# A 21-slab weight ring, 12 early slabs, six early gathers and warm-up matmuls in a two-layer decoder with expert retrieval

## What was changed

- The ring has 21 slabs instead of 16, and 12 instead of 8 slabs of pw1 are issued ahead of the wait for gather 62.
- Room for it: the gates are stored with 4 columns for each gather instead of 64; `wv` is a zeroed buffer of 124 columns with the 4 gated columns at column 60, and `value` reads a window of it that is shifted by the gather's place; `cat` lies in `q_heads`; the float32 remainders `rest` of the split of the token rows lie in gather buffer 6 and their source `h_three` in buffer 7.
- In the first step of each layer GpSimd issues gathers 0 to 5, then spreads the gates, and waits with gather 6 until the last part of the split is done. In the other steps the gates are spread after the third gather, as before.
- TensorE runs warm-up matmuls (256 columns, result unused) ahead of `value` at gathers 11 to 14 of layer 0's last step (1, 1, 1 and 2), one after the last `value`, and one after the transposes of layer 0's result.

```diff
 PARTS = 3
 
 GM_FIRST = 3
-RING = 16
+RING = 21
 PICK_AT = (0, 6)
-PW1_EARLY = 8
+PW1_EARLY = 12
 SUMMED = (0, 2, 1, 4, 3, 6, 5, 7)
 WARM_BEHIND = {5: 3, 6: 2}
 POOL_CHUNKS = (1, 3, 5)
 SLAB = 1024
 UV = 8
 WV = 4
+COLS = 4
+PAD = 60
+H_AT = 7
+REST_AT = 6
+WARM_AT_END = {11: 1, 12: 1, 13: 1, 14: 2}
 
 CONSTS = [("conv_cols", 5 * KC), ("lat_gain", QCH + KVCH), ("col_gain", 2), ("gm_bias", 4 * SLOT),
-          ("halo", 1), ("set_mask", 2 * SETS), ("group_sel", 2 * GROUPS), ("tok_mask", 4 + 2), ("v_gain", 4),
+          ("halo", 1), ("set_mask", 2 * SETS), ("group_sel", 2 * GROUPS), ("tok_mask", 4 + 4), ("v_gain", 4),
           ("rope_gain", 2 * ROPE), ("ident3", STACK), ("stack_sel", 2 * PARTS * STACK), ("causal", SEQ), ("gm_causal", NBLK * SLOT), ("taps", KC * TAPS)]
 CONST_AT = {}
 for _name, _n in CONSTS:
...
         sq_win = sb("sq_win", [P, KC, SLOT])
         sq_sum = sb("sq_sum", [P, SLOT])
         warm_rows = sb("warm_rows", [P, 256])
-        cat = sb("cat", [P, KC, SLOT])
         n_std = sb("n_std", [P, 2, OWN])
         tok_std = sb("tok_std", [P, 4])
         tok_r = sb("tok_r", [P, 4])
...
         q_scale = stat[:, 15, 8:12]
         x_std, x_r = stat[:, 14, 9:12], stat[:, 14, 12:15]
         q_heads = sb("q_heads", [P, LISTS * SLOTS[0]])
+        cat = q_heads[:, 0:KC * SLOT].rearrange("p (c k) -> p c k", k=SLOT)
         keys = sb("keys", [P, LISTS, NKEYS])
         block_out = sb("block_out", [P, 2, BLOCK])
         sel = [sb(f"sel{i}", [PARTS * STACK, STACK * TOPK * SIDE[i]], BF16) for i in range(2)]
         stack = [sb(f"stack{i}", [PARTS * STACK, D], BF16) for i in range(2)]
-        rest = [sb(f"rest{i}", [PARTS * STACK, D]) for i in range(2)]
         iota16 = sb("iota16", [P, TOPK])
         row_start = sb("row_start", [P, TOPK])
         row_step = sb("row_step", [P, TOPK - 1])
...
         NSTEP = sum(STEPS)
         idx = sb("idx", [P, NSTEP, GROUPS], I32)
         gate_t = sb("gate_t", [P, NSTEP, GROUPS])
-        gate_w = sb("gate_w", [P, 2, GROUPS * 64])
+        gate_w = sb("gate_w", [P, 2, GROUPS * COLS])
         dots = sb("dots", [P, NSTEP * GROUPS])
         acts = sb("acts", [P, NSTEP * GROUPS])
-        wv = sb("wv", [P, WV, 64])
+        wv = sb("wv", [P, WV, 2 * PAD + COLS])
         scratch = sb("scratch", [P, 2832])
         bank = [ctx.enter_context(nc.psum_tensor(f"bank{b}", [P, 512], F32)) for b in range(4)]
         wide = [ctx.enter_context(nc.psum_tensor(f"wide{b}", [P, 1024], F32)) for b in range(2)]
...
         conv_n = part(KC, OWN)
         conv_h = part(KC, OWN)
         y_tok = part(BLOCK)
-        h_three = part(2, KC, PARTS * STACK)
+        h_three = shaped(uv[H_AT][:, 0:2 * KC * PARTS * STACK], (2, KC, PARTS * STACK))
+        rest = [uv[REST_AT][0:PARTS * STACK, i * D:(i + 1) * D] for i in range(2)]
 
 
         part = carve(scratch, 2832)
...
             pool.memset(ones[:, :], 1.0)
             pool.memset(eps[:, :], EPS)
             pool.memset(warm[:, :], 1.0).then_inc(S("c_ones"), 1)
+            pool.memset(wv[:, :, :], 0.0).then_inc(S("wv_zero"), 1)
             pool.memset(ident[:, :], 0.0).then_inc(S("pool_step"), 1)
             pool.wait_ge(S("pool_step"), 1)
             pool.affine_select(out=ident[:, :], in_=ident[:, :], compare_op=ALU.not_equal, fill=1.0, base=0,
...
                                 conv_gained(pool, at)
                     for at in range(2 * len(POOL_CHUNKS) - 2, KC):
                         conv_gained(pool, at)
-
-                    pool.wait_ge(S("wv_ready"), GROUPS * STEPS[0])
-                pool.memset(gate_w[:, :, :], 0.0).then_inc(S("pool_step"), 1)
-                per = PER_GATHER[layer]
-                pool.wait_ge(S("pool_step"), 2 + layer)
                 for step in range(STEPS[layer]):
                     sg = STEPS[0] * layer + step
                     pool.wait_ge(S("idx_ready"), sg + 1)
...
                         if n >= UV:
 
                             pool.wait_ge(S("uv_used"), n - UV + 1)
+                        if step == 0 and m == REST_AT:
+
+                            pool.wait_ge(S(f"part{PARTS - 1}"), 2 + layer)
                         r = gather_rows(layer, q)
                         pool.indirect_dma_start(uv[n % UV][0:r, :], None, t[f"uv{layer}"],
                                                 bass.IndirectOffsetOnAxis(ap=idx[0:r, sg, q:q + 1], axis=0)
                                                 ).then_inc(S(f"uv_landed{n % UV}"), 16)
-                        if m == 2:
+                        if m == (2 if step else REST_AT - 1):
 
                             pool.wait_ge(S("gate_ready"), sg + 1)
-                            if step >= 2:
+                            if sg >= 2:
                                 pool.wait_ge(S("wv_ready"), GROUPS * (sg - 1))
-                            w = gate_w[:, sg % 2, :]
-                            pool.tensor_tensor(bass.AP(tensor=w.tensor, offset=w.offset, ap=[list(w.ap[0]), [64 + per, GROUPS], [1, per]]),
-                                               gate_t[:, sg, :].unsqueeze(2).broadcast_to([P, GROUPS, per]),
-                                               tok_mask[layer].unsqueeze(1).broadcast_to([P, GROUPS, per]),
+                            pool.tensor_tensor(gate_w[:, sg % 2, :].rearrange("p (q k) -> p q k", k=COLS),
+                                               gate_t[:, sg, :].unsqueeze(2).broadcast_to([P, GROUPS, COLS]),
+                                               tok_mask[layer].unsqueeze(1).broadcast_to([P, GROUPS, COLS]),
                                                ALU.mult).then_inc(S("gate_spread"), 1)
 
 
...
                                   start=True, stop=True)
                 a.then_inc(S("h_spread"), 1)
 
-            def value(n, first_one, last_one):
+            def value(n, q, first_one, last_one):
 
                 pe.wait_ge(S("wv_ready"), n + 1)
                 width = D * slots // P
+                at = PAD - PER_GATHER[layer] * q
                 for tile in range(P // slots):
-                    a = pe.matmul(bank[0][tile * slots:(tile + 1) * slots, 0:width], wv[:, n % WV, 0:slots],
+                    a = pe.matmul(bank[0][tile * slots:(tile + 1) * slots, 0:width], wv[:, n % WV, at:at + slots],
                                   uv[n % UV][:, D + width * tile:D + width * (tile + 1)], start=first_one, stop=last_one)
                 a.then_inc(S("uv_used"), 1)
 
...
                     nxt = work[m + 1] if m + 1 < GROUPS else gathers(layer, step + 1)[0] if step + 1 < STEPS[layer] else None
                     if nxt:
                         broadcast(*nxt)
-                    value(n, step == 0 and m == 0, nxt is None)
+                    if layer == 0 and step == STEPS[0] - 1 and m in WARM_AT_END:
+                        keep_warm(pe, WARM_AT_END[m], 1)
+                    value(n, q, step == 0 and m == 0, nxt is None)
+            if layer == 0:
+                keep_warm(pe, 1, 1)
 
             pe.wait_ge(S("y_out"), layer + 1)
             for c in range(D * slots // P // P):
                 a = pe.transpose(bank[2][:, c * P:(c + 1) * P], y_tok[:, c * P:(c + 1) * P], ident[:, :])
             a.then_inc(S("y_turned"), 1)
+            if layer == 0:
+                keep_warm(pe, 1, 1)
 
         @block.tensor
         def _(pe):
...
                     if n >= WV:
 
                         act.wait_ge(S("uv_used"), n - WV + 1)
-                    act.activation(wv[:, n % WV, 0:slots], gate_w[:, sg % 2, 64 * q:64 * q + slots], ACT.Copy,
+                    if n == 0:
+                        act.wait_ge(S("wv_zero"), 1)
+                    act.activation(wv[:, n % WV, PAD:PAD + COLS], gate_w[:, sg % 2, COLS * q:COLS * (q + 1)], ACT.Copy,
                                    scale=acts[:, n:n + 1]).then_inc(S("wv_ready"), 1)
             act.wait_ge(S("uv_used"), GROUPS * (STEPS[0] * layer + STEPS[layer]))
             width = D * slots // P
...
             slot, group = part % slots, part // slots
             masks.append(((slot % per)[:, None] == pair // side) & (group[:, None] == pair % side))
             sels.append((slot // per)[:, None] == _np.arange(GROUPS))
-            toks.append((part // (TOPK * side))[:, None] == _np.arange(per))
+            toks.append((part // (TOPK * side))[:, None] == _np.where(_np.arange(COLS) < per, _np.arange(COLS), -1))
         c["set_mask"] = _np.concatenate(masks, axis=1).astype(f32)
         c["group_sel"] = _np.concatenate(sels, axis=1).astype(f32)
         c["tok_mask"] = _np.concatenate(toks, axis=1).astype(f32)
```

More of the change, by code:

```diff
@@ L210, in build @@
         group_sel = shaped(const("group_sel"), (2, GROUPS))
-        tok_mask = [const("tok_mask")[:, 0:4], const("tok_mask")[:, 4:6]]
+        tok_mask = [const("tok_mask")[:, 0:4], const("tok_mask")[:, 4:8]]
         rope_gain = shaped(const("rope_gain"), (2, ROPE))
```

## The computation

```python
def rms_norm(x, g):
    xf = x.astype(jnp.float32)
    y = xf * lax.rsqrt(jnp.mean(xf * xf, axis=-1, keepdims=True) + EPS)
    return (y * g.astype(jnp.float32)).astype(x.dtype)
...
def conformer_conv(h, w_pw1, b_pw1, w_dw, b_dw, norm_gain, w_pw2, b_pw2):
    z = h @ w_pw1 + b_pw1
    a, g = jnp.split(z, 2, axis=-1)
    z = a * jax.nn.sigmoid(g)
    z = lax.conv_general_dilated(z, w_dw[:, None, :].astype(z.dtype), window_strides=(1,),
                                 padding=[(CONV_WIDTH - 1, 0)],
                                 dimension_numbers=('NWC', 'WIO', 'NWC'),
                                 feature_group_count=CONV_CH) + b_dw
    z = jax.nn.silu(rms_norm(z, norm_gain))
    return z @ w_pw2 + b_pw2

def peer_layer(h, w_q, sub_keys, expert_u, expert_v):
    B, S, D = h.shape
    hb = h.reshape((B * S) // PEER_BLOCK, PEER_BLOCK, D)

    def retrieve(xb):
        T = xb.shape[0]
        q = (xb @ w_q).reshape(T, PEER_HEADS, 2, PEER_HALF)
        s = jnp.einsum('thcd,chnd->thcn', q, sub_keys, preferred_element_type=jnp.float32)
        top_s, top_i = lax.top_k(s, PEER_TOPK)
        cand_s = top_s[..., 0, :, None] + top_s[..., 1, None, :]
        cand_i = top_i[..., 0, :, None] * PEER_N_KEYS + top_i[..., 1, None, :]
        best_s, best_pos = lax.top_k(cand_s.reshape(T, PEER_HEADS, PEER_TOPK * PEER_TOPK), PEER_TOPK)
        idx = jnp.take_along_axis(cand_i.reshape(T, PEER_HEADS, PEER_TOPK * PEER_TOPK), best_pos, axis=-1)
        gate = jax.nn.softmax(best_s, axis=-1).astype(xb.dtype)
        act = jax.nn.gelu(jnp.einsum('thkd,td->thk', expert_u[idx], xb))
        return jnp.einsum('thk,thkd->td', gate * act, expert_v[idx])

    return lax.map(retrieve, hb).reshape(B, S, D)
...
def reference(x, positions, ...):
    for layer in range(DEPTH):
        i = layer // 2
        if layer % 2 == 0:
            h = rms_norm(x, mix_norm_even[i])
            x = x + parallel_gmlp_mla(h, positions, w_in[i], ...)
        else:
            h = rms_norm(x, mix_norm_odd[i])
            x = x + conformer_conv(h, conv_w_pw1[i], ...)
        h = rms_norm(x, ffn_norm[layer])
        x = x + peer_layer(h, peer_w_q[layer], peer_sub_keys[layer], peer_u[layer], peer_v[layer])
    return x
```

## The kernel as it stood

| | |
|---|---|
| time, median of 3 runs | 476.6 us (475.56 to 477.32) |
| profiled execution | 479.43 us; span of its slowest core 477.6 us, of all cores 460.7 to 477.6 us |
| TensorE busy | 337.8 us (71%) |
| VectorE / ScalarE / GpSimd busy | 238.7 / 135.8 / 119.9 us |
| DMA | 146.36 MB, mean 306 GB/s over the span |
| chain that ended last | DMA 44% (gathers alone 40%), TensorE 27%, VectorE 17%, ScalarE 5%, GpSimd 3% |

### One profiled run, no edit

How to read it: one execution, slowest core, us unless ns; L and a number is a source line. 1 busy time by engine, 2 the same in 40 slices (tenths; PEclk the granted TensorE clock), 3 DMA queues, 4 the chain that set the end, 5 groups by cost and what they waited for, 6 DMA issues and landing times.

```text
span 477.6 us, 4903 instructions; the slowest of 8 cores (460.7 to 477.6 us)
## 1 busy us (share of the span) xinstructions
PE 337.8 (71%) x1669; PEld 114.4 (24%) x1669; DVE 238.7 (50%) x607; ACT 135.8 (28%) x356; POOL 119.9 (25%) x179
## 2 busy tenths in 40 slices
PE   5999978856974488646876576788963462866665
PEld 3434433533110111101101111145631211111110
DVE  3613463687534846375643444339526268534333
ACT  3132560574211232122311111144341432211111
POOL 3203000052433125221532330007301540533200
PEclk8899998979888669766976868579897575755555
DMA  8999967989999999999999999499993999999992
GB/s 218 324 334 339 333 226 214 322 282 294 341 342 303 353 333 340 312 338 331 344 326 318 323 344 344 125 304 327 346 367 108 298 313 328 341 349 341 344 366 123
DMA packets 27018, 146.36 MB, mean 306 GB/s; under 512 B 3184, under 2 KB 3312, under 8 KB 14704
## 3 DMA queue, kind: packets, MB, share of 16 engines
q0 software_dynamic: 13600, 98.57, 61.5%
q1 hardware_dynamic: 13392, 47.47, 30.4%
HBM read 145.90 MB, written 0.13 MB: 306 GB/s over the span
## 4 chain that ended last, share of the span: by engine, by line
DMA 44%; PE 27%; DVE 17%; ACT 5%; issue 4%; POOL 3%; SPq 0%; DVEq 0%; POOLq 0%; ACTq 0%
DMA sb_arena<-uv,sb_idx 40%; PE bank L600 6%; PE wide L496 5%; DVE sb_junk L1156 4%; POOL sb_arena L453 2%; PE bank L653 2%; DMA sb_ring<-w_q 2%; DMA sb_ring<-w_in 2%; PE bank L655 1%; PE bank L670 1%; PE wide L670 1%; DVE sb_arena L1361 1%; PE wide L591 1%; ACT sb_wv L922 1%; PE wide L674 1%
## 5 line engine op out<-in xcount | busy, mean ns | idle before, releaser
L1156 DVE SCALAR_TENSOR_TENSOR sb_junk<-wide,sb_arena 128x1024 bf16<-128x1024 f32 x96 | 117.5, 1224 | 137.9 <-DMA sb_arena<-uv,sb_idx 101.7
L600 PE MATMUL bank<-sb_arena,sb_wv 128*64 128x512 f32 (+1 forms) x512 | 120.8, 683 | 72.9 <-ACT sb_wv L922 71.3
L453 POOL DMA_INDIRECT sb_arena<-uv,sb_idx x96 | 93.2, 971 | 255.5 <-PE bank L600 166.0
L591 PE MATMUL wide<-sb_stack,sb_sel 96*128 96x512 bf16 x192 | 77.5, 497 | 6.3 <-issue 6.3
L917 ACT ACTIVATE sb_acts<-sb_dots 128x1 f32<-128x1 f32 x96 | 19.4, 203 | 189.5 <-DVE sb_junk L1156 189.1
L600 PEld LDWEIGHTS bank<-sb_arena,sb_wv 128*64 128x64 f32 (+1 forms) x512 | 21.6, 149 | 139.2 <-ACT sb_wv L922 133.2
L496 PE MATMUL wide<-sb_ring,sb_h_win 128*64 128x256 f32 (+1 forms) x384 | 42.2, 412 | 8.8 <-DMA sb_ring<-w_q 3.8
L591 PEld LDWEIGHTS wide<-sb_stack,sb_sel 96*128 96x128 bf16 x192 | 12.5, 107 | 92.3 <-issue 80.6
L922 ACT ACTIVATE sb_wv<-sb_gate_w,sb_acts 128x64 f32<-128x64 f32 (+1 forms) x96 | 32.5, 339 | 3.2
L496 PEld LDWEIGHTS wide<-sb_ring,sb_h_win 128*64 128x64 f32 (+1 forms) x384 | 22.3, 137 | 23.7 <-DMA sb_ring<-w_q 4.2
L572 PE MATMUL bank<-sb_consts,sb_scratch 128*128 128x16 f32 x12 | 3.2, 347 | 27.2 <-DVE sb_scratch L1137 27.2
(11 more groups left out here) (238 smaller groups left out, 345.0 us busy)
## 6 DMA issues: line engine op xcount, KB each, us to landing
sb_ring<-w_q SPq DMA_DIRECT2D x32, 512.0 KB, 12.3
sb_ring<-pw SPq DMA_DIRECT2D x24, 512.0 KB, 10.9
sb_ring<-w_in SPq DMA_DIRECT2D x8, 512.0 KB, 19.3
sb_ring<-w_out SPq DMA_DIRECT2D x8, 512.0 KB, 18.7
sb_ring<-w_in SPq DMA_DIRECT2D x8, 336.0 KB, 9.6
sb_keys<-keys SPq DMA_DIRECT2D x2, 1024.0 KB, 16.6
sb_arena<-uv,sb_idx POOLq DMA_INDIRECT x96, 19.5
sb_arena<-xT SPq DMA_DIRECT2D x2, 640.0 KB, 6.3
```

Source lines behind the costliest of these rows:

```text
L453: pool.indirect_dma_start(uv[n % UV][0:r, :], None, t[f"uv{layer}"], bass.IndirectOffsetOnAxis(ap=idx[0:r, sg, q:q + 1], axis=0)).then_inc ...
L591: a = pe.matmul(wide[n % 2][:, cols], sel[layer][:, col * P:(col + 1) * P], stack[which][:, cols], start=True, stop=True)
L600: a = pe.matmul(bank[0][tile * slots:(tile + 1) * slots, 0:width], wv[:, n % WV, 0:slots], uv[n % UV][:, D + width * tile:D + width * (til ...
L1156: dve.scalar_tensor_tensor(out=junk[:, :], in0=wide[n % 2][:, :], scalar=1.0, in1=uv[n % UV][:, 0:D], op0=ALU.mult, op1=ALU.mult, accum_ou ...
```

## A guess before measuring

Two DMA-full gather stretches, about 205 and 100 us, were taken as fixed; only the compute chain between could shorten. Ring 1.5, warm-up 2 and early gathers 1 sum to 4.5 us, giving 472.1 us, range 467.5 to 476.5.

## On the chip

The kernel now needs 0.8% less time.

The changed kernel took 473.9 us (471.89 to 476.47) against 477.83 us for the kernel before, measured beside each other: a ratio of 0.992, 95% interval 0.9896 to 0.9944: a small gain, clear of noise. The forecast was 472.1 us, faster.

What follows compares the result with a forecast made beforehand.

Steps and rivals of the forecast that it cites:

- the ring with the early slabs: Four more pw1 slabs ahead of layer 0's gathers make w_q1 slabs land about 6 us sooner; gain 1.5 us.
- the warm-up: End of layer 0: a faster clock shortens pw1, the last values and transposes by 3.4 us; 2 us counted.
- the early gathers: Start of layer 1: six early gathers gain at most 1 us, from a DMA share of 0.94 at 369 to 386 us.
- The gap at 60 to 84 us: Ahead of layer 0's gathers: 6.7 us of DMA stand empty, and 6.2 us of early slabs flow into them.
- The gathers start and end when they did: Layer 0's gathers: expected to keep their start and end despite four more slabs (2.1 MB) ahead of them.
- The wait for w_q1: Chain between the gather stretches: it waits only 1.7 us for the w_q1 slabs, so the gain is 1.5 us.
- Counted at nothing: The smaller gate writes were said to lie off the path, with no gain counted for them.
- The strongest way to slower: Early slabs push layer 0's gathers back 6.2 us, the chain wins back only 1.5: 481.3 us; slower had chance 0.08.

Runs made afterwards that it cites:

- the first pair: The kernel before and the changed kernel, measured and profiled beside each other: 477.83 and 473.9 us, ratio 0.992.

## Review

### Why the prediction was right

The forecast was a gain of 4.5 us from three terms, one for the ring with the early slabs, one for the warm-up, one for the early gathers. The gain was 0.8% (ratio 0.992, interval 0.9896 to 0.9944), which is 3.8 us, and the measured time of 473.9 us lay in the stated range. The terms did not come out one by one: the misses below offset each other, and that much of the sum's fit is luck. All times called "on the second chip" are of later runs on one chip, where the kernel before took 485.1 and 484.5 us.

**The main cause** is the ring of 21 slabs together with the 12 early slabs. With both put back to 16 and 8, and the warm-up and the six early gathers kept, nothing of the gain was left: 485.17 us, ratio 1.0014 (0.9975 to 1.0052), against 480.7 us and 0.994 (0.9892 to 0.9988) for the whole change on the same chip, which is 4.4 us faster (2.4 to 6.1 us). Between the two the DMA engines' empty time from 60 us to layer 0's first gather is 5.9 and 0.1 us, and the stretch from the Silu of the convolution module to layer 1's first pick, in which the slabs of w_q1 are awaited, 17.3 and 12.5 us. With only the new storage in place (ring 16, 8 early slabs, gates after the third gather, no warm-up) the kernel took 485.94 us.

**How far empty DMA time explains it.** The kernel moves 146 MB a core, so its time is that volume at the rate of the full engines, plus the time in which they stand empty. On the second chip they were empty for 30.6 us of the span with only the new storage and for 25.3 us with the whole change, 5.3 us less, and the times differ by 5.2 us; but the mean spans of the same two profiles differ by 6.9 us. In the first pair the empty time fell from 31.5 to 29.5 us, only 2.0 of the 3.9 us by which the mean span fell. The rest lies in the rate outside the empty time, 334.4 GB/s before and 335.7 GB/s after over the whole span, and no run shows that the change causes it: in layer 0's gathers the rate was 334.4 and 334.2 GB/s, and the seven profiles of the second chip range from 325 to 330 GB/s there.

**The gap at 60 to 84 us takes the early slabs: right, at the wide ring.** The prediction put four slabs of 6.2 us in an empty stretch of 6.7 us. From the kernel before to the changed one the bytes moved ahead of the first gather rose by 1.7 of the slabs' 2.1 MB, and the empty time from 60 us to that gather fell from 4.8 to 0.1 us in the mean. With the ring back at 16 slabs but 12 early ones, 5.2 us ahead of the gathers stayed empty and layer 0's gathers took 216.3 us, 5.8 us more than with 8 early slabs. With ring 21 and 8 early slabs the stretch at 60 to 84 us filled, and the emptiness moved behind it: 3.6 us ahead of the first gather and 3.1 us behind it.

**"The gathers start and end when they did": nearly.** They started when they did (97.5 and 97.6 us) and took 207.2 us in the mean instead of 205.9 us: the last 0.3 MB of the early slabs ran against them, about 1 us of DMA, though cores differ by more than that. On the second chip they took 211.8 us with 12 early slabs and 207.4 us with 8, both at ring 21. What the early slabs save at w_q1 (17.4 us from Silu to pick, then 12.5 us) they cost there almost in full, so that those two kernels could not be told apart.

**The wait for w_q1, 1.5 us: right for the first pair, too small as a general size.** The chain of the traced core waited 1.7 us; the mean of its eight cores from Silu to first pick was 13.9 us and fell to 12.5 us. On the second chip it was 14.8 us with only the new storage, and 17.3 us with warm-up matmuls and early gathers beside it. The wait was read on one core, where it was smaller than on others: it took 16.0 and 17.1 us from Silu to pick on cores 4 and 6 of the same trace.

**The warm-up, counted 2 of 3.4 us: right in kind, somewhat large.** From layer 0's result to the Silu the mean fell from 30.7 to 29.4 us, 1.3 us, and 28 matmuls of pw1 on core 1 from 4.60 to 3.24 us. The clock at 308 to 316 us there rose from 0.50, the 1.2 GHz level, to 0.89. What TensorE did before it rose was the warm-up pair (four instructions, 1.91 us) between two `value` groups, where it had stood idle for 1.57 us before the change. The Trainium skill, in "TensorE: Matmul & The Clock Gate", section "What's actually happening", says that the throttled state is the default and that activity releases it; the trace agrees, with 6.21 us for the 28 products without the warm-up on a core whose clock stood at 0.50 from 312 to 320 us. Taking the warm-up out of the whole change cost 1.5 us in that stretch; the kernel took 482.81 us instead of 480.7 us, which isn't clear of noise. How much it pays depends on when the weights come: at ring 16 and 8 early slabs the compute was 1.8 us shorter with it and the stretch with the wait for w_q1 2.5 us longer. The prediction added the two terms, but where the products need both the compute ahead of them and the slabs, the later of the two counts.

**Six early gathers, at most 1 us: mis-sized.** Layer 1 from its first gather to its last `value` went from 106.8 to 104.8 us in the mean, 2.0 us, and putting the gates back behind the third gather cost 1.5 us in that stretch on the second chip (107.3, then 108.8 us). The bound of 1 us came from the DMA share of 0.94 in one window of 17 us on one core, which began 1.7 us after the first gather. Over the first 24 us and all cores the empty time was 3.1 us before and 2.3 us after, so empty time explains 0.8 of the 2.0 us, and 1.3 us on the second chip (3.7, then 2.4 us). The rest was not traced.

**Counted at nothing: 0.5 us.** From layer 1's first pick to its first gather it took 10.6 us before and 10.1 us after. The prediction had put the smaller gate writes off the path. Every kernel with the new storage has the 10.1 us. The change drops the clearing of the gate buffer and the waits around it ahead of that gather, but no run took these away alone, so the cause is not shown.

**The strongest way to slower** said that the early slabs are not absorbed and that only 1.5 us come back, 481.3 us. With 12 early slabs at ring 16 the first half came true (5.8 us more in the gathers than with 8 early slabs), but 4.7 us came back at w_q1, and the two kernels differ by 0.6 us, with an interval of -1.2 to 2.8 us.

**What stays open.** That the four early slabs are needed for the gain is not shown: with ring 21 and 8 early slabs the kernel took 482.05 us, ratio 0.9955 (0.9913 to 0.9998), which the 0.994 of the whole change is not clear of. Nor is it clear why the wide ring pays by itself. That kernel is 3.9 us faster than the one with ring 16 and 8 early slabs (1.3 to 5.2 us), though the empty DMA time was nearly the same (30.1 and 30.7 us) and so was the wait for w_q1; the gather rates were 329.9 and 326.6 GB/s. Whether this is chance or an effect of the ring on the rate wasn't tried.

### What to carry to other kernels

When two long DMA-bound stretches hold a kernel, add up the empty DMA time of every stretch over all cores before and after. It shows where a rearrangement of loads can win, but a difference in rate of 1% weighs as much here (about 3 us in 300), so the sum alone does not give the time. A deeper buffer fills a gap only if there is something to load into it, and an earlier load is free only if there is a gap: with the narrow ring the early slabs cost 5.8 us in the gathers. Moving a load ahead can also only shift the time from one stretch to another, as here at the wide ring (4.4 us more in the gathers, 4.9 us less at w_q1). A chain that runs beside a queue of loads ends with the later of the two, so terms for a faster step and for earlier loads do not add up, and a single core's wait is a poor size for either.

### What was not expected of the hardware

A core's DMA engines ran faster when one other core's stood empty. The window from 300 to 304 us of the changed kernel (the profile of all cores; the rows are those of cores 2, 3, 6 and 7, in this order):

```profile
300.00:304.00 4.00, 0.79 (x2) 0.29 (x4) 1.43 (x3) 0.50 (x2) 0.00 (x0) 0.82 0.09 29
...
300.00:304.00 4.00, 3.46 (x16) 1.85 (x14) 1.21 (x4) 0.60 (x1) 0.00 (x0) 0.71 1.04 426
...
300.00:304.00 4.00, 4.00 (x42) 2.70 (x40) 1.67 (x4) 2.50 (x4) 0.00 (x0) 1.00 1.02 424
...
300.00:304.00 4.00, 2.48 (x10) 1.07 (x10) 1.63 (x5) 0.89 (x4) 0.00 (x0) 1.00 0.10 26
```

Core 3 moved 426 GB/s while core 2 moved 29, and core 6 moved 424 while core 7 moved 26. Over all windows of 4 us from 60 to 460 us in which a core's own share was at least 0.95, the mean was 334.3 GB/s with the core of the same pair (0 and 1, 2 and 3, and so on) as full (662 windows) and 398.5 GB/s with that core at 0.35 or less (24 windows); before the change it was 333.8 GB/s (630 windows) and 397.6 GB/s (16 windows). The Trainium skill says in "HBM Reference", section "Specifications (TRN2)", that the two cores of a pair share the bandwidth of their memory, about 358 GB/s each, and that one alone reaches about 425 GB/s; the trace agrees for the one alone (424 and 426 GB/s), and the shared rate was lower here, 334 GB/s. So a gap on one core need not be wholly lost to the chip. How much of it comes back was not measured.
